# Down projection of a ConvFFN: whole-tile residual loads in two buffers, output tile tracked in quarters, last weight blocks tile by tile

## The edit

Group 0's residual is loaded as whole tiles of 1 MB into two buffers `xg`, the first two at the start of the stage and each next one when the buffer has been read; `gf[1]`, the gate row for the last two tiles, is loaded after group 0 in place of one of them. `f` has a `Buf` for each quarter (tile and column block) instead of one per tile. Group 0's residual add and store are one operation and one transfer per tile instead of two. In group 1's last column block, pieces 0 to 2 go through all five tiles as before; pieces 3, 4 and 5 are then taken together, tile after tile, with the evacuation, the norm, the residual and the store of a tile right behind its matmuls, in two parts (four for the last tile). For that the last six weight pieces have a slot plan of their own, with a fourth slot (11).

```diff
@@ -534,7 +534,8 @@
     ent = [("wup", j, 4096) for j in range(NJ)]
     for grp in range(2):
         ent += [("wdn", i, 4096 if i % 6 < 5 else 2048) for i in range(24)]
-    plan("U", [8, 9, 10], ent)
+    plan("U", [8, 9, 10], ent[:-6])
+    plan("D", [10, 8, 9, 11, 10, 8], ent[-6:])
 
     def pump():
         while wst["issued"] < len(wplan):
@@ -1574,57 +1575,85 @@
 
 
     mem.free(h2, raw, oa[0], oa[1], ob)
-    gf = [mem.at(R5 + i * 8192, [128, D], F32, f"gf{i}x") for i in range(2)]
-    for v in range(2):
-        S.dma("sp", gf[v][:], vrows[2 + v:3 + v, :].partition_broadcast(128), r=[VSCR], w=gf[v].b)
-    f = mem.at(R1, [128, 5, D], F32, "f", nb=5)
-    xh = [mem.at(R2 + 24576 + i * 4096, [128, 1024], F32, f"xh{i}x") for i in range(2)]
+    gf = [mem.at(R5, [128, D], F32, "gf0x"), None]
+    S.dma("sp", gf[0][:], vrows[2:3, :].partition_broadcast(128), r=[VSCR], w=gf[0].b)
+    xg = [mem.at(R2 + 24576, [128, D], F32, "xg0x"), mem.at(R5 + 8192, [128, D], F32, "xg1x")]
+
+    def xg_load(ti):
+        S.dma("sp", xg[ti % 2][:], xmd[ti * 128:(ti + 1) * 128, :], r=[XMD[ti]], w=xg[ti % 2].b)
+
+    xg_load(0)
+    xg_load(1)
+    f = mem.at(R1, [128, 5, D], F32, "f", nb=20)
     S.op("dve", lambda e: e.memset(ssq[:], 0.0), w=ssq.b)
+
+    def d_mm(grp, q, bank, piece, wt, wb):
+        ti = grp * 5 + q
+        nj = 8 if piece < 5 else 4
+        wv = wt[:, 0:nj * 512].rearrange("p (j n) -> p j n", n=512)
+        for jj in range(nj):
+            j = piece * 8 + jj
+            tl, aj = act_of[j]
+            S.op("pe", lambda e: e.matmul(pbank[bank][:, :], tl[:, aj, ti * 128:(ti + 1) * 128], wv[:, jj, :],
+                                          start=(j == 0), stop=(j == NJ - 1)), r=wb + [tl.b[aj]], w=PB(bank), sig=(jj == nj - 1))
+
+    def d_evac(grp, q, cc, bank):
+        ti = grp * 5 + q
+        v = 0 if ti < 8 else 1
+        cs = slice(cc * 512, (cc + 1) * 512)
+        S.op("act", lambda e: e.activation(f[:, q, cs], pbank[bank][:, :], AF.Square, accum_out=ssq[:, ti, cc:cc + 1]),
+             r=PB(bank), w=[f.b[q * 4 + cc], ssq.b[ti]])
+        S.op("dve", lambda e: e.tensor_tensor(f[:, q, cs], pbank[bank][:, :], gf[v][:, cs], ALU.mult),
+             r=PB(bank) + gf[v].b, w=[f.b[q * 4 + cc]])
+
+    def d_out(grp, q, xm_, xmb, parts):
+        ti = grp * 5 + q
+        S.op("dve", lambda e: e.tensor_reduce(rsm[:, ti:ti + 1], ssq[:, ti, :], AX.X, ALU.add), r=[ssq.b[ti]], w=[rsm.b[ti]])
+        rstd(rsm[:, ti:ti + 1], [rsm.b[ti]], eps[:, 0:1], 1.0 / D)
+        n_ = D // parts
+        for k in range(parts):
+            hs = slice(k * n_, (k + 1) * n_)
+            fb_ = f.b[q * 4 + k * 4 // parts:q * 4 + (k + 1) * 4 // parts]
+            S.op("dve", lambda e: e.scalar_tensor_tensor(f[:, q, hs], f[:, q, hs], rsm[:, ti:ti + 1], xm_[:, hs], ALU.mult, ALU.add),
+                 r=[rsm.b[ti]] + xmb, w=fb_)
+            S.dma("sp", y[ti * 128:(ti + 1) * 128, hs], f[:, q, hs], r=fb_, w=[Buf()], is_out=True)
+
     nb = (5 * NJ) % 8
-    xm5 = None
     for grp in range(2):
         for cc in range(4):
             bs = [(nb + i) % 8 for i in range(5)]
             nb = (nb + 5) % 8
-            for pc_ in range(6):
-                wt, wb, wi = w_take("wdn", cc * 6 + pc_)
-                nj = 8 if pc_ < 5 else 4
-                wv = wt[:, 0:nj * 512].rearrange("p (j n) -> p j n", n=512)
+            last = grp == 1 and cc == 3
+            if grp == 1 and cc == 2:
+                w_open("D")
+            for piece in range(3 if last else 6):
+                wt, wb, wi = w_take("wdn", cc * 6 + piece)
                 for q in range(5):
-                    ti = grp * 5 + q
-                    for jj in range(nj):
-                        j = pc_ * 8 + jj
-                        tl, aj = act_of[j]
-                        S.op("pe", lambda e: e.matmul(pbank[bs[q]][:, :], tl[:, aj, ti * 128:(ti + 1) * 128], wv[:, jj, :],
-                                                      start=(j == 0), stop=(j == NJ - 1)), r=wb + [tl.b[aj]], w=PB(bs[q]), sig=(jj == nj - 1))
+                    d_mm(grp, q, bs[q], piece, wt, wb)
                 w_rel(wi)
-                if grp == 1 and cc == 3 and pc_ == 1:
+                if last and piece == 1:
                     mem.free(actA)
                     xm5 = mem.at(R3, [128, 5, D], F32, "xm5", nb=5)
                     for q in range(5):
                         S.dma("sp", xm5[:, q, :], xmd[(5 + q) * 128:(6 + q) * 128, :], r=[XMD[5 + q]], w=[xm5.b[q]])
-            cs = slice(cc * 512, (cc + 1) * 512)
+            if not last:
+                for q in range(5):
+                    d_evac(grp, q, cc, bs[q])
+                continue
+            rest = [(piece,) + w_take("wdn", cc * 6 + piece)[:2] for piece in (3, 4, 5)]
             for q in range(5):
-                ti = grp * 5 + q
-                v = 0 if ti < 8 else 1
-                S.op("act", lambda e: e.activation(f[:, q, cs], pbank[bs[q]][:, :], AF.Square, accum_out=ssq[:, ti, cc:cc + 1]),
-                     r=PB(bs[q]), w=[f.b[q], ssq.b[ti]])
-                S.op("dve", lambda e: e.tensor_tensor(f[:, q, cs], pbank[bs[q]][:, :], gf[v][:, cs], ALU.mult),
-                     r=PB(bs[q]) + gf[v].b, w=[f.b[q]])
-        for q in range(5):
-            ti = grp * 5 + q
-            S.op("dve", lambda e: e.tensor_reduce(rsm[:, ti:ti + 1], ssq[:, ti, :], AX.X, ALU.add), r=[ssq.b[ti]], w=[rsm.b[ti]])
-            rstd(rsm[:, ti:ti + 1], [rsm.b[ti]], eps[:, 0:1], 1.0 / D)
-            for hf in range(2):
-                hs = slice(hf * 1024, (hf + 1) * 1024)
-                if grp == 0:
-                    xm_, xmb = xh[hf][:], xh[hf].b
-                    S.dma("sp", xm_, xmd[ti * 128:(ti + 1) * 128, hs], r=[XMD[ti]], w=xmb)
-                else:
-                    xm_, xmb = xm5[:, q, hs], [xm5.b[q]]
-                S.op("dve", lambda e: e.scalar_tensor_tensor(f[:, q, hs], f[:, q, hs], rsm[:, ti:ti + 1], xm_, ALU.mult, ALU.add),
-                     r=[rsm.b[ti]] + xmb, w=[f.b[q]])
-                S.dma("sp", y[ti * 128:(ti + 1) * 128, hs], f[:, q, hs], r=[f.b[q]], w=[Buf()], is_out=True)
+                for (piece, wt, wb) in rest:
+                    d_mm(grp, q, bs[q], piece, wt, wb)
+                d_evac(grp, q, cc, bs[q])
+                d_out(grp, q, xm5[:, q, :], [xm5.b[q]], 2 if q < 4 else 4)
+        if grp == 0:
+            for q in range(5):
+                d_out(grp, q, xg[q % 2][:], xg[q % 2].b, 1)
+                if q + 2 < 5:
+                    xg_load(q + 2)
+            mem.free(*xg)
+            gf[1] = mem.at(R5 + 8192, [128, D], F32, "gf1x")
+            S.dma("sp", gf[1][:], vrows[3:4, :].partition_broadcast(128), r=[VSCR], w=gf[1].b)
     S.finish()
     return nc
```

## The computation

```python
def block(x, mod, rope, state0, norms, mixer_p, ffn_p):
    ...
    x = x + (gate_m * rmsnorm(m, g_post_m)).astype(x.dtype)
    h = rmsnorm(x, g_pre_f) * (1.0 + scale_f) + shift_f
    u = dwconv3(h @ ffn_w_up, ffn_conv)
    a, b = jnp.split(u, 2, axis=-1)
    f = (jax.nn.gelu(a, approximate=True) * b) @ ffn_w_down
    x = x + (gate_f * rmsnorm(f, g_post_f)).astype(x.dtype)
    return x, st
```

## Where the time went without the edit

| what | value |
|---|---|
| median of three runs | 3453.54 us (3452.94 to 3457.86) |
| the profiled execution: its own time / span of the slowest core | 3449.89 us / 3448.9 us (core 5) |
| spans of the eight cores | 3430.3 to 3448.9 us |
| mean granted TensorE clock, per core | 0.920 to 0.924 of full speed |
| busy share of the span: TensorE, VectorE, ScalarE | 83%, 42%, 30% |
| down projection, first to last matmul (L1598) | 2979 to 3413 us |
| TensorE waiting in it for VectorE's write of `f` (L1612) | 51.3 us, one wait |

### Profiler output for the unedited kernel

One profiled execution on the slowest core, in us unless ns is written; L12 is line 12 of the kernel. 1 busy time (PEld: TensorE's weight loads), 2 busy tenths in 40 slices (PEclk: granted clock), 3 DMA queues, 4 the chain that ended last, 5 costly groups with the idle time before them and its releaser, 6 DMA issues.

```text
span 3448.9 us, 43806 instructions; the slowest of 8 cores (3430.3 to 3448.9 us)
## 1 busy us (share of the span) xinstructions
PE 2869.4 (83%) x15470; PEld 1516.2 (44%) x15470; DVE 1446.9 (42%) x3116; ACT 1046.2 (30%) x2047; POOL 116.0 (3%) x223
## 2 busy tenths in 40 slices
PE   1876575878787887886999999899999999999495
PEld 0443343434334444443555544455555555544142
DVE  2543344455555666664222224455555555300102
ACT  0444352344444222221111114444444444200000
POOL 0000000000000000000000000000000000000000
PEclk9977787989898998998999999999999999999798
DMA  7133424353445343342332364333333333577766
GB/s 143 40 77 105 106 62 100 59 108 68 82 80 118 78 88 80 66 89 43 72 57 55 74 137 144 96 61 61 61 60 62 61 61 61 108 128 133 159 110 177
DMA packets 61377, 304.31 MB, mean 88 GB/s; under 512 B 7551, under 2 KB 19519, under 8 KB 31848
## 3 DMA queue, kind: packets, MB, share of 16 engines
q0 software_dynamic: 31536, 211.11, 34.9%
q1 hardware_dynamic: 29624, 90.39, 8.2%
HBM read 475.83 MB, written 36.73 MB: 149 GB/s over the span
## 4 chain that ended last, share of the span: by engine, by line
PE 69%; DVE 11%; DMA 9%; ACT 6%; issue 4%; SPq 1%; DVEq 0%; ACTq 0%; POOL 0%; POOLq 0%
PE pb L1516 22%; PE pb L1598 10%; PE pb L1397 8%; PE pb L1214 6%; PE pb L990 4%; PE pb L1405 4%; PE pb L830 3%; PE pb L718 2%; PE pb L775 2%; PE pb L1443 2%; PE pb L1303 2%; DMA xin0x<-x 1%; DMA xh1x<-xmd 1%; DMA w3s0x<-w3b 1%; DMA w3s1x<-w3b 1%
## 5 line engine op out<-in xcount | busy, mean ns | idle before, releaser
L1516 PE MATMUL pb<-h,ring 128*128 128x512 bf16 (+1 forms) x4224 | 765.9, 345 | 13.2 <-DVE h L760 8.9
L1516 PEld LDWEIGHTS pb<-h,ring 128*128 128x128 bf16 x4224 | 414.3, 98 | 363.8 <-issue 16.8
L990 PE MATMUL pb<-ring,hT 128*128 128x512 bf16 x1280 | 305.5, 395 | 45.8 <-ACT Gs0x L1012 28.1
L1397 PE MATMUL pb<-hT,ring 128*128 128x512 bf16 (+1 forms) x1536 | 287.1, 345 | 0.0
L1214 PE MATMUL pb<-hT,ring 128*128 128x512 bf16 (+1 forms) x1152 | 233.3, 358 | 0.0
L1598 PE MATMUL pb<-ring,actB 128*128 128x512 bf16 x1000 | 222.4, 379 | 0.0
L990 PEld LDWEIGHTS pb<-ring,hT 128*128 128x128 bf16 x1280 | 125.9, 101 | 192.7 <-issue 68.5
L1397 PEld LDWEIGHTS pb<-hT,ring 128*128 128x128 bf16 x1536 | 150.8, 98 | 128.7 <-issue 3.4
L1598 PE MATMUL pb<-ring,actA 128*128 128x512 bf16 x640 | 141.7, 383 | 51.3 <-DVE f L1612 51.3
L1443 PE MATMUL pb<-ring,merged 128*128 128x512 bf16 x640 | 146.4, 389 | 18.5 <-DVE h L753 10.7
L1525 ACT ACTIVATE uraw<-pb 128x512 f32<-128x512 f32 (+1 forms) x264 | 137.7, 521 | 67.5 <-DVE ob L1175 32.8
(11 more groups left out here) (367 smaller groups left out, 3718.8 us busy)
## 6 DMA issues: line engine op xcount, KB each, us to landing
ring<-wada POOLq DMA_DIRECT2D x48, 1024.0 KB, 15.5
ring<-wup POOLq DMA_DIRECT2D x44, 1024.0 KB, 8.4
ring<-wdn POOLq DMA_DIRECT2D x40, 1024.0 KB, 10.0
ring<-wqkvg POOLq DMA_DIRECT2D x16, 1024.0 KB, 11.7
ring<-wmg POOLq DMA_DIRECT2D x16, 1024.0 KB, 8.4
kscr<-Kst SPq DMA_DIRECT2D x8, 1280.0 KB, 5.2
y<-f SPq DMA_DIRECT2D x20, 512.0 KB, 3.8
ring<-whyA POOLq DMA_DIRECT2D x8, 1024.0 KB, 10.0
```

The costliest lines, as they stand in the source:

```text
L990: S.op("pe", lambda e: e.matmul(pbank[bank][:, :], hT[:, kc, ti * 128:(ti + 1) * 128], wv[:, kc % 8, :], start=(kc == 0), stop=(kc == 15)) ...
L1397: S.op("pe", lambda e: e.matmul(pbank[b0 + i_][:, 0:n_], wg[:, kc, i_ * 128:(i_ + 1) * 128], hT[:, kc, c0:c0 + n_], start=(kc == 0), stop= ...
L1516: S.op("pe", lambda e: e.matmul(ps, wv[:, kc, p * 128:(p + 1) * 128], h2[:, kc, c0:c0 + n_], start=(kc == 0), stop=(kc == 15)), r=wb + [h2 ...
```

## Forecast, written ahead of the run

The prediction took TensorE to bound the down projection except at two seams, where group 1's first evacuations wait and behind the last matmul. Savings of 40 and 23 us sum to 63 us, giving 3390 us, range 3376 to 3409.

## On the chip

Run time went down by 1.7%.

The changed kernel takes 3395.43 us (median of 4), 58.1 us less than the 3453.54 us of before; against runs of before beside it the ratio is 0.983, 95% interval 0.981 to 0.985.

What follows compares the result with a forecast made beforehand.

Steps and rivals of the forecast that it cites:

- The main cause: First seam, between groups 0 and 1: nine half loads in series make TensorE's 51.3 us wait; 40 us saved (26 to 51).
- The wait that remains: First seam: the fifth tile lands near 3230 us, so TensorE's wait is some 11 us instead of 51.
- The faster rate: First seam, once TensorE stands still: loads on SyncE's queue take 5.5 us per MB, against 10 while weights run.
- The end: Second seam, behind the last matmul: early tiles finish under the matmuls, the span ends near 3426 us, 23 us saved.
- its rival: First seam: deeper store queue fights the weights, 145 us instead of 101, giving 3474 us; chance of slower 0.03.

## Looking back

### Why the prediction was right

The forecast was 3390 us, in a range of 3376 to 3409; 3395.4 was measured. Point by point:

- **The main cause.** In the kernel before, the five tiles of group 0 got their residual through two buffers of half a tile, but only one load was ever in flight: each stood in SyncE's program behind the store of the half before, and that store waits for its addition. Nine loads followed one another, and from VectorE's last evacuation of group 0 to its first of group 1 it was 101 us; TensorE, which needs those banks, stood for 51.3 us of them. The prediction named this chain of loads, and it was right. With the new end but group 0 as before the kernel took 3427.5 us, so group 0's part is worth 32 of the 58 us. With the old buffer size but the loads issued one step earlier it took 3404.9 us: the order of issue alone brings 23 of these 32 us, and doubling the buffers brings the other 9 or 10. Whole tiles as such bring nothing that the times show: four halves in the same memory took 3395.3 us, with a wait of 7.5 to 14.9 us on the eight cores (1.3 to 13.0 with whole tiles).
- **The wait that remains** was put at 11 us and is 13.0 on the slowest core (1.3 to 13.0 on all). The forecast counted 6 MB on SyncE's queue ahead of the last addition, at 10 us per MB while weights stream and 5.5 once TensorE stands still, so that the fifth tile lands near 3230 us. It landed at 3237.0: from 3176.6 us the 6 MB took 60.4 us, so 10.1 per MB. The faster rate came only in part: while TensorE stood, from 3227 to 3240 us, SyncE's queue moved 1.79 MB, 7.3 us per MB, and weights issued before still held 55.6% of the engines' time. That the wait came out near 11 all the same is partly luck: TensorE reached it some 5 us later than in the kernel before (3227.1, not 3221.9 us), having waited 4.2 us for weights. It restarted 33 us earlier than before, not 40. What sets the rate seems to be the share of the DMA engines that the weights leave. In 3168 to 3222 us the weights hold 71.1% of the engines' time and SyncE's queue 29.4%, together all of it. The Trainium skill, "DMA: Bandwidth & Descriptors", section "Issuing engines are not separate DMA queues", says that DMAs started by SyncE and by GpSimd run on the same 16 engines and interleave; the trace agrees, with shares that add up to 100.5%. No run changed the weights' share, so this is a reading and not a test.
- **The end** was put at 23 us saved, between the last tile's own work and a bound of ten stores in a row at 2.65 us from when the residual has landed. That term was mis-sized: behind the last matmul 8.1 us are left, not 13, so 28.1 us are saved. The residual loads land in 19.3 us and not 25.0, and the stores do not queue up: the two of the first tile go out at 3370.9 and 3372.1 us and take 2.7 us each, so they overlap, and TensorE needs 4.3 us for the next tile. The prediction also credited the tile order with all of it. About 15 us come from tracking `f` in quarters: with the old end, the quarters shorten it from 36.2 to 21.4 us, and in the changed kernel without them the time is 3409.5 us, 14 us more. The tile order, with its slot plan, takes the end from 21.4 to 8.1 us, and some of that is given back: the run without the two took 3399.2 us, only 4 us more than the changed kernel (8 us by the ratios to before, with intervals that overlap). What the slot plan does by itself was not tried.
- **What the sum left out.** TensorE now waits 7.9 us for weights on the slowest core: 4.2 while group 0's residual is loaded, and 3.7 in the last column block, where the load of the last piece takes 15.1 us beside the five residual loads. And some 2.5 us go to more matmuls at a lower clock after a wait. The forecast had the fight between SyncE's transfers and the weights only as its rival, with 3474 us. The fight is there (a weight piece lands after 16.7 us, not 12.8) but costs 7.9 us and not the gain. An estimate of why, not tested: a piece of 1 MB feeds 40 matmuls, 8.6 us at 0.216 us each, and of three slots two can be loading, so a load may take some 17 us before TensorE stands. The errors partly cancel: 5 us more saved at the end, against 2 us more of the wait, 8 us for weights and 2.5 for the clock. That the sum was only 5 us off is owed to this too, and not to each term being right.

### What to carry to other kernels

A buffer pair hides a load only if the load is issued early: where one engine's program issues loads and stores in turn, look at the distance in time between two issues to the two buffers, and move the load ahead of the store that waits. Track a tile as finely as it is stored, or the second half's update waits for the first half's store; such waits did not hide under the matmuls here (21.1 us of waits, an end 19.8 us longer). And count what a deeper queue takes from the stream beside it: here, with the DMA share at 1.0, weight loads that had been in time on the slowest core were waited for, 7.9 us in all.

### What was unexpected of the hardware

A byte costs different DMA time on the two queues. In the window quoted above the weights take 71.1% of the engines' time for 6.10 MB and SyncE's transfers 29.4% for 5.14 MB, about twice as much per MB. So a full DMA share does not stand for one rate: at 0.99 to 1.01 the trace has 208, 217 and, while residual loads dominate, 420 GB/s. Why weights are the dearer was not tried.

A short wait can cost clock as well. Windows of the changed kernel, the wait at 3218 us and the matmuls after it, the matmuls after the long wait at 3227, and the wait at 3361 us with the matmuls after it (granted clock third from the end):

```profile
3218.30:3221.70 3.40, 0.00 (x0) 0.00 (x0) 1.17 (x3) 1.45 (x5) 0.53 (x1) 1.00 1.06 258
3221.80:3227.00 5.20, 5.20 (x24) 2.24 (x24) 0.00 (x0) 0.18 (x1) 0.00 (x0) 1.00 1.05 148
...
3240.10:3244.00 3.90, 3.86 (x10) 1.45 (x11) 1.09 (x2) 0.69 (x2) 0.00 (x0) 0.52 1.00 336
```

```profile
3361.30:3364.90 3.60, 0.00 (x0) 0.00 (x0) 0.00 (x0) 0.00 (x0) 0.00 (x0) 0.78 0.92 273
3364.90:3369.00 4.10, 4.06 (x10) 1.46 (x11) 0.75 (x2) 0.87 (x3) 0.00 (x0) 0.50 1.01 420
```

After the first wait TensorE goes on at full clock, 24 matmuls in 5.2 us; after the other, as long to within 0.2 us, at half of it (1.2 GHz), 10 matmuls in 4.1 us, as after the wait of 13 us. The Trainium skill, "TensorE: Matmul & The Clock Gate", section "Part 1: The HAM clock gate", gives 1.2 and 2.4 GHz as the two states; the rows agree with both, and of these two waits only one cost anything; why, no run shows.
